# One projection tile for rope key and decay input, a rope rotation by writes to other partitions, running layernorm sums and bf16 decay logits in a decoder layer

## What was changed

The `krs` and `alr` projections are gone. One tile `kr` holds the 64 rope columns on partitions 0 to 63 and three copies of the 16 decay columns above them. VectorE makes the swapped half of the rope key by writing to other partitions (five operations where there were three). The weight blocks `BA` and `BQ` shrink from 512 to 384 columns. For ln2 of groups 0 to 2, the first six chunks are summed on VectorE (values and squares), and TensorE gets one matmul for the six. The decay logits become one bf16 matmul a head over 128 rows that hold high, middle and low parts; VectorE splits the weights once in the first group, and the latents once a group. In the output projection `wo` two tiles start together instead of four, and in the order of the latents `cstat` moves ahead of `q` 2.

```diff
--- before.py
+++ after.py
 PV_LNIN_G, PV_LNIN_B, PV_LN1_G, PV_LN1_B, PV_LN2_G, PV_LN2_B = 0, 8, 16, 24, 32, 40
-PV_BGATE, PV_GLAG, PV_QG, PV_KVG, PV_INVF, PV_ONE = 48, 64, 72, 75, 77, 78
+PV_BGATE, PV_GLAG, PV_QG, PV_KVG, PV_INVF, PV_ONE, PV_PART = 48, 64, 72, 75, 77, 78, 79
 
 BLOCKS = [
-    ('BA', 8, 512), ('BQ', 8, 512), ('KVK', 2, 1024), ('KVV', 2, 1024),
+    ('BA', 8, 384), ('BQ', 8, 384), ('KVK', 2, 1024), ('KVV', 2, 1024),
...
 
+LN_SUMMED = 6
 LN_PASSES = [(g, w, a) for g in range(NG) for w in (1, 2) for a in range(len(parts(g, w)))]
...
@@ -216,8 +217,6 @@
         T.tile(('cstat', g), 6)
         T.ring(('kr', g), 'F', F)
         T.tile(('qstat', g), 7)
-        T.ring(('krs', g), 'F', F)
-        T.ring(('alr', g), 'F', F)
         for h in range(8):
...
@@ -426,6 +428,10 @@
             ring = [16, 17, 18, 19, 36, 37]
             p = 8 * k + c
             return ring[2 * (p % 3)], ring[2 * (p % 3) + 1]
+
+        def in_sums(g, w, c):
+
+            return w == 2 and g + 1 < NG and c < LN_SUMMED
 
         GSQ = [[24, 25, 26, 27], [0, 1, 4, 5]]
 
...
@@ -565,18 +571,27 @@
                 k = LN_PASSES.index((g, w, a))
                 cols = parts(g, w)[a]
                 sums, squares = ('lnsum', g, w, a), ('lnsq', g, w, a)
+                first = LN_SUMMED - 1 if in_sums(g, w, 0) else 0
                 for c in chunks:
+                    if c < first:
+                        continue
                     s1, s2 = ln_pair(k, c)
-                    if c == 0:
+                    if c == first:
                         claim(*sums)
                         claim(*squares)
-                    pe.wait_ge(ln_in, 16 * k + 2 * c + 1)
-                    ins = e.matmul(T[sums][:, 0:cols.stop - cols.start], ONES[:, :], AR[:, s1, cols], start=(c == 0), stop=(c == 7))
+                    if first and c == first:
+                        pe.wait_ge(ln_sum_step, 5 * g + 5)
+                    else:
+                        pe.wait_ge(ln_in, 16 * k + 2 * c + 1)
+                    ins = e.matmul(T[sums][:, 0:cols.stop - cols.start], ONES[:, :], AR[:, s1, cols], start=(c == first), stop=(c == 7))
                     if c == 7:
                         ins.then_inc(T.fills(*sums), 1)
-                    pe.wait_ge(ln_in, 16 * k + 2 * c + 2)
-                    ins = e.matmul(T[squares][:, 0:cols.stop - cols.start], ONES[:, :], AR[:, s2, cols], start=(c == 0), stop=(c == 7))
-                    ins.then_inc(ln_in_used if c < 7 else T.fills(*squares), 1)
+                    if first and c == first:
+                        pe.wait_ge(ln_square_step, 5 * g + 5)
+                    else:
+                        pe.wait_ge(ln_in, 16 * k + 2 * c + 2)
+                    ins = e.matmul(T[squares][:, 0:cols.stop - cols.start], ONES[:, :], AR[:, s2, cols], start=(c == first), stop=(c == 7))
+                    ins.then_inc(ln_in_used if c < 7 else T.fills(*squares), 1 + first if c == first else 1)
 
             def trailing_stats(g, w, a, c):
 
...
@@ -604,17 +619,15 @@
                 if g > 0:
                     ln_stats(g - 1, 2, 0, [6, 7])
                 wq, s, n = weights('BQ', g)
-                pe.wait_ge(*((s, n) if g else (latent_in[1], 16)))
-                for i in range(3):
+                pe.wait_ge(s, n)
+                for i in range(2):
                     proj(('q', g, i), wq, i * 128, rb)
                 stat(('cstat', g), lat_sq, 5 * g, [5, 6])
+                proj(('q', g, 2), wq, 256, rb)
                 if g == 0:
                     pe.wait_ge(w_in[0], 16)
                 proj(('kr', g), wv, 0, rb)
                 stat(('qstat', g), lat_sq, 5 * g + 2, [7, 8, 9])
-                proj(('krs', g), wv, 128, rb)
-                pe.wait_ge(s, n)
-                proj(('alr', g), wq, 384, rb)
                 wv, s, n = weights('KVK', g)
                 pe.wait_ge(s, n)
                 for i in range(2):
...
@@ -753,13 +766,11 @@
                     branch_tile('my', g, c)
                     if c % 4 == 0:
 
-                        pe.wait_ge(wa_in, 16)
-                        pe.wait_ge(*T.done('alr', g))
+                        pe.wait_ge(z_weights, 4)
+                        pe.wait_ge(z_parts, 5 * g + 5)
                         for h in (c // 2, c // 2 + 1):
                             claim('z', g, h)
-                        for h in (c // 2, c // 2 + 1):
-                            rows = slice(32 * h, 32 * h + 32)
-                            e.matmul(T[('z', g, h)], WA2[rows, :], A4[rows, :], start=True, stop=True).then_inc(T.fills('z', g, h), 1)
+                            e.matmul(T[('z', g, h)], WZ[:, h * P:(h + 1) * P], AR[:, 17, :], start=True, stop=True).then_inc(T.fills('z', g, h), 1)
 
                 for pair in range(2):
                     heads = (2 * pair, 2 * pair + 1)
...
@@ -844,15 +855,12 @@
                             wv, s, n = weights(f'WOUT{c // 4}', g)
                             wvs.append(wv)
                             pe.wait_ge(s, n)
-                        if (a, c) == (0, 3):
-                            proj_together([('wo', g, i, 0) for i in range(4)], [(wvs[0], i * 128) for i in range(4)], [AR[:, 28 + k, :] for k in range(8)], 7, lambda k: (merged, 8 * g + k + 1), cols)
-                        if (a, c) < (0, 4):
+                        if (a, c) == (0, 1):
+                            proj_together([('wo', g, i, 0) for i in range(2)], [(wvs[0], i * 128) for i in range(2)], [AR[:, 28 + k, :] for k in range(8)], 7, lambda k: (merged, 8 * g + k + 1), cols)
+                        if (a, c) < (0, 2):
                             continue
                         proj(('wo', g, c, a), wvs[c // 4], c % 4 * 128, [AR[:, 28 + k, :] for k in range(8)], chunk_ready=lambda k: (merged, 8 * g + k + 1), cols=cols)
-                        if a:
-                            trailing_stats(g, 1, a, c)
-                        else:
-                            ln_stats(g, 1, 0, ((0,), (1, 2), (3,), (4, 5))[c - 4])
+                        trailing_stats(g, 1, a, c)
                 ln_stats(g, 1, 1, [6])
 
                 for hf in range(2):
...
@@ -1049,7 +1057,16 @@
                 for c in chunks:
                     s1, s2 = ln_pair(k, c)
                     act.wait_ge(*(T.done('wo', g, c, a) if w == 1 else T.done('f2', g, 1, c, a)))
-                    if 8 * k + c >= 3:
+                    if in_sums(g, w, c):
+                        if g == 0:
+                            act.wait_ge(rope_kept, 48)
+                        if c >= 2:
+                            act.wait_ge(ln_square_step, 5 * g + c - 1)
+                        e.activation(TMP[:, 4 + c % 2, cols], R32[:, c, cols], AF.Square).then_inc(ln_in, 2)
+                        continue
+                    if in_sums(g, w, 0):
+                        act.wait_ge(*T.full('lnsq', *LN_PASSES[k - 1]))
+                    elif 8 * k + c >= 3:
                         kk, cc = (k, c - 3) if c >= 3 else (k - 1, c + 5)
                         act.wait_ge(*(T.full('lnsq', *LN_PASSES[kk]) if cc == 7 else (ln_in_used, 7 * kk + cc + 1)))
                     e.activation(AR[:, s1, cols], R32[:, c, cols], AF.Copy).then_inc(ln_in, 1)
...
@@ -1099,19 +1116,21 @@
             for g in range(NG):
 
                 for i, key in enumerate((('c', g, 0), ('c', g, 1), ('q', g, 0), ('q', g, 1), ('q', g, 2))):
+                    if i == 4:
+                        if g > 0:
+                            act.wait_ge(*T.done('lnsq', g - 1, 2, 0))
+                            act.wait_ge(ff_h, 32 * g)
+                        rstd(('cstat', g), 256, rstd_ready, 1)
                     act.wait_ge(*T.full(*key))
                     if g > 0:
                         act.wait_ge(*T.full('f2', g - 1, 1, 7, 0))
                     e.activation(AR[:, 5 + i, :], T[key], AF.Square).then_inc(lat_sq, 1)
-                if g > 0:
-                    act.wait_ge(*T.done('lnsq', g - 1, 2, 0))
-                    act.wait_ge(ff_h, 32 * g)
-                rstd(('cstat', g), 256, rstd_ready, 1)
                 rstd(('qstat', g), 384, rstd_ready, 0)
                 if g == 0:
                     rope_sines(0, TMP[:, 3, :], TMP[:, 2, :])
-                act.wait_ge(*T.full('alr', g))
-                e.activation(A4[:, :], T[('alr', g)], AF.Identity, bias=pvc(PV_ONE), scale=1.0).then_inc(T.empties('alr', g), 1)
+                act.wait_ge(*T.full('kr', g))
+                act.wait_ge(z_parts, 5 * g)
+                e.activation(A4[64:128, :], T[('kr', g)][64:128, :], AF.Identity, bias=PV[64:128, PV_ONE:PV_ONE + 1], scale=1.0).then_inc(alr_kept, 1)
                 for h in KT_BY_ACT:
                     copy_out(KT[:, h, g * TG:(g + 1) * TG], ('kt', g, h))
                 if g == NG - 1:
...
@@ -1276,6 +1295,38 @@
                     dve.wait_ge(*T.done('o', g, p, hl))
```

(125 more changed lines are left out.)

## The computation

```python
def token_mixer(h, cos, sin, w_in, w_gla_a2, b_gla_a2, ...):
    q_g, k_g, v_g, r_g, a_lr, q_lat, kv_lat, gate_logits = jnp.split(h @ w_in, offsets, axis=-1)
    log_a = jax.nn.log_sigmoid((a_lr @ w_gla_a2 + b_gla_a2)) / GLA_TAU      # a_lr has 16 columns
    o_gla = gla_chunked(q_g, k_g, v_g, log_a)                               # gated linear attention
    y_gla = (rms_norm(o_gla) * silu(r_g)) @ w_o_gla
    q = rms_norm(q_lat, q_a_norm_g) @ w_q_b          # 8 heads, 128 + 64 rope
    c_kv = rms_norm(kv_lat[..., :256], kv_a_norm_g)
    k_rope = apply_rope(kv_lat[..., 256:], cos, sin) # 64 columns, shared by the heads
    k_nope, v = split(c_kv @ w_kv_b)
    y_mla = causal_attention(q, k_nope, k_rope, v) @ w_o_mla
    return (g_gla * y_gla + g_mla * y_mla) @ w_out

h = layer_norm(x)
h = layer_norm(ALPHA * h + token_mixer(h, ...))               # ln1
h = layer_norm(ALPHA * h + square(relu(h @ w_ff1)) @ w_ff2)   # ln2
```

## The kernel as it stood

| what | value |
|---|---|
| median of 3 runs | 1381.02 us (1380.62 to 1404.02) |
| profiled execution, its own time | 1385.06 us |
| its span on the slowest core (core 1) | 1383.3 us; the cores 1371.8 to 1383.3 |
| granted TensorE clock, mean of each core | 0.994 to 0.997 |
| TensorE (PE) busy | 1313.5 us, 95%, 8272 matmuls |
| VectorE (DVE) busy | 715.3 us, 52%, 1283 instructions |
| ScalarE (ACT) busy | 792.6 us, 57%, 1357 instructions |
| chain that ended last, by engine | PE 81%, ACT 6%, issue 5%, DVE 4%, DMA 3% |

### One profiled run, no edit

How to read it: one execution, slowest core, us unless ns; L and a number is a source line. 1 busy time by engine, 2 the same in 40 slices (tenths; PEclk the granted TensorE clock), 3 DMA queues, 4 the chain that set the end, 5 groups by cost and what they waited for, 6 DMA issues and landing times.

```text
span 1383.3 us, 24900 instructions; the slowest of 8 cores (1371.8 to 1383.3 us)
## 1 busy us (share of the span) xinstructions
PE 1313.5 (95%) x8272; PEld 660.8 (48%) x8272; DVE 715.3 (52%) x1283; ACT 792.6 (57%) x1357; POOL 83.9 (6%) x158
## 2 busy tenths in 40 slices
PE   5899999999999999999989999999999999999996
PEld 3444455444444547444434454744443444556455
DVE  7654558362674556545445355654544334556235
ACT  3676757133578675414467867541447877757135
POOL 1000000000000000000000000000000000000000
PEclk9999999999999999999999999999999999999998
DMA  9929779998755867999771586899977128676881
GB/s 163 168 36 152 123 130 189 190 183 178 128 163 104 144 114 145 204 189 175 136 164 62 100 147 112 155 204 179 174 140 152 45 62 146 117 134 123 152 153 62
DMA packets 46474, 193.47 MB, mean 140 GB/s; under 512 B 6032, under 2 KB 11408, under 8 KB 29200
## 3 DMA queue, kind: packets, MB, share of 16 engines
q0 software_dynamic: 25760, 153.10, 65.5%
q1 hardware_dynamic: 20160, 38.35, 9.0%
q10 hardware_dynamic: 432, 0.43, 0.1%
HBM read 329.49 MB, written 15.47 MB: 249 GB/s over the span
## 4 chain that ended last, share of the span: by engine, by line
PE 81%; ACT 6%; issue 5%; DVE 4%; DMA 3%; another core or an unknown queue 1%; DVEq 0%; ACTq 0%; SPq 0%; POOLq 0%
PE psb L480 52%; PE psb L492 4%; PE psb L781 4%; PE psb L697 4%; PE psb L678 4%; PE psb L516 3%; DMA ws<-wstream 2%; PE psb L676 2%; ACT AR L1133 2%; PE psb L727 1%; PE psb L578 1%; PE psb L574 1%; DMA AR<-x 1%; PE psb L712 1%; PE psb L762 1%
## 5 line engine op out<-in xcount | busy, mean ns | idle before, releaser
L480 PE MATMUL psb<-Rb,ws 128*128 128x512 bf16 x2096 | 471.7, 379 | 3.0 <-ACT TMP L1173 1.2
L480 PE MATMUL psb<-AR,ws 128*128 128x512 bf16 (+1 forms) x2000 | 390.2, 348 | 8.7 <-DMA ws<-wstream 2.8
L480 PEld LDWEIGHTS psb<-Rb,ws 128*128 128x128 bf16 x2096 | 202.5, 98 | 247.5 <-issue 16.0
L480 PEld LDWEIGHTS psb<-AR,ws 128*128 128x128 bf16 x2000 | 193.9, 98 | 187.9 <-issue 21.4
L1173 ACT ACTIVATE TMP<-psb 128x512 f32<-128x512 f32 x128 | 73.8, 602 | 204.4 <-PE psb L480 186.5
L1133 ACT ACTIVATE AR<-psb 128x1024 bf16<-128x1024 f32 (+1 forms) x144 | 139.0, 976 | 40.5 <-PE psb L676 38.7
L1626 POOL DMA_DIRECT2D ws<-wstream x148 | 78.6, 531 | 1247.0 <-PE psb L480 1084.5
L1579 DVE TENSOR_TENSOR AR<-TMP 128x512 bf16<-128x512 f32 x128 | 85.1, 687 | 68.0 <-ACT TMP L1173 68.0
L1055 ACT ACTIVATE AR<-R 128x256 bf16<-128x256 f32 (+1 forms) x104 | 47.6, 458 | 121.8 <-DVE R L1394 67.6
L697 PE MATMUL psb<-AR,V 64*128 64x512 bf16 (+3 forms) x640 | 91.4, 345 | 5.7 <-ACT AR L1133 4.7
L678 PE MATMUL psb<-AR,KT 64*128 64x512 bf16 (+3 forms) x640 | 83.8, 345 | 8.1 <-DVE TMP L1515 4.2
(11 more groups left out here) (170 smaller groups left out, 1573.4 us busy)
## 6 DMA issues: line engine op xcount, KB each, us to landing
ws<-wstream POOLq DMA_DIRECT2D x134, 1024.0 KB, 12.5
AR<-x_features SPq DMA_DIRECT2D x12, 512.0 KB, 51.6
h_spill<-AR SPq DMA_DIRECT2D x24, 256.0 KB, 22.9
out<-TMP SPq DMA_DIRECT2D x24, 256.0 KB, 2.8
R<-h_spill SPq DMA_DIRECT2D x24, 256.0 KB, 3.9
ws<-wstream POOLq DMA_DIRECT2D x7, 768.0 KB, 9.4
ws<-wstream POOLq DMA_DIRECT2D x10, 512.0 KB, 10.2
xin<-x SPq DMA_DIRECT2D x6, 512.0 KB, 14.1
```

The costliest lines, as they stand in the source:

```text
L480: ins = e.matmul(T[key][0:m, 0:cols.stop - cols.start], wv[:, kc, col0:col0 + m], rhs[kc][:, cols], start=(kc == 0), stop=(kc == n - 1))
```

## Forecast, written ahead of the run

TensorE was taken to bound most of the kernel, VectorE the stretch from the latents to the first scores. The terms +3 - 6.5 - 3.5 - 3 gave -10 us, so 1371 us, range 1360 to 1381.

## On the chip

The kernel now needs 0.67% more time.

The changed kernel takes 1389.04 us, the kernel before 1382.81 us in the same set of runs (medians of 20 executions each). The ratio is 1.0067, 95% interval 1.0048 to 1.0086, which would be 9 us. In some executions of either kernel a few cores run at a lower clock and the time is longer, so the plain comparison is that of the executions under 1395 us, 15 of the changed kernel with a median of 1388.57 us and 14 of the kernel before with 1381.59 us. So the change made the kernel 7 us slower, where 10 us faster was predicted.

A forecast was written before the change was run, and what follows sets the result against it.

The forecast's parts named there:

- VectorE sets the pace from the latents to the first scores: From the latents to the first scores, VectorE and not TensorE was said to bound, with 3.6 us of removed matmuls a group.
- That stretch costs 0 to 6 us, 3 likeliest: Latents to first scores: a net change of 0 to +6 us over four groups, +3 likeliest, despite 14 us of matmuls removed.
- a last key tile 1 us later in each group: Key tiles before the first scores: VectorE's copies come 1.3 us later, so the last key tile comes about 1 us later.
- the first score waiting instead of the second: Start of the scores: the shorter ring puts the last rope query into bank 0-1, so the first score waits; no separate size.
- Splitting the weights costs the first group 2 to 3 us: First group, latents to first scores: splitting the weights adds seven operations, some 2 to 3 us.
- Weights that arrive earlier return up to 1.5 us, once or twice: Latents to first scores: weights arriving earlier can return up to 1.5 us, once or twice.
- Running layernorm sums give 6.5 us back: Between f2 tiles: five layernorm pairs of 0.43 us in three groups give 6.5 us back, and VectorE keeps up.
- Two output tiles instead of four save 3 us: Output projection: claiming two wo banks instead of four avoids most of the 4.5 us gate-product wait, counted as 3 us saved.
- The decay logits save 3.5 us: Decay logits: the z matmuls fill 9.0 us, and in bf16 take about 3.5 us less.
- Splitting the latents hides behind the gate projections: At the gate projections: VectorE's splitting of the latents is hidden behind them; no cost was put into the sum.
- the terms away from the group starts: Outside latents to first scores, TensorE bounds and cuts count: layernorm sums -6.5, decay logits -3.5, output tiles -3 us.
- a slower end of 1389 us: Strongest slower case: the VectorE-bound stretch costs 3 us a group, 6 in the first; ln sums lost to waits; near 1389 us.

## Review

### Why the prediction was wrong

The main cause of the 7 us: the projection tile took 64 matmuls (13.8 us) out of a stretch where VectorE sets the pace, and made that stretch 16 us longer, with 2 us more in the attention of the first group. With that tile alone undone, everything else of the change kept, the kernel took 1371.92 us, 0.78% faster than before and 17 us faster than the changed one, with 13.8 us more work on TensorE.

Step by step:

1. *VectorE sets the pace from the latents to the first scores.* Right. With the separate projections put back, or with only three VectorE operations for the key, the time from the latents' statistics to the first value tile is the same 11.52 us in the last two groups. The removed matmuls had stood where TensorE would otherwise wait: for the scaled q latents (1.62 us), the rope key's bank (1.42 us) and a key tile's copy (1.21 us in the last group).

2. *That stretch costs 0 to 6 us, 3 likeliest.* This term failed: it measured +16 us in the group starts. Three things were in it.
   - The two operations more hold back the key's bank and the key copies. An operation on 64 or 32 partitions took 0.67 to 0.69 us, as one on 128 does. Predicted was a last key tile 1 us later in each group; with three operations instead of five (the exchange of the key's two halves and the copy of the key to the upper partitions left out) the stretch to the first value tile shrank by 1.6 to 2.0 us a group, some of it clock.
   - The shorter bank ring puts the last rope query in front of the first score. The prediction saw this, as the first score waiting instead of the second, and gave it no price of its own. With the ring moved on by two places in groups 1 to 3 each of them got 1.9 us shorter and the attention behind not a bit longer.
   - The clock was left out. In the last group waits of 1.62, 1.42 and 1.21 us stand within 8 us, and in the other groups waits of 0.36 to 2.95 us. In every group 3.4 to 6.8 us at half clock followed on every core, and in the last group of the slowest core the 16 value matmuls took 5.18 instead of 3.6 us. In the first group six cores fell to half clock once more at the first scores, which is the 2 us more in its attention. With 18 to 22 matmuls on constants in the waits of each group the value tiles ran at full clock again and the kernel took 1384.85 us: 4 us less with 76 matmuls more. The Trainium skill, page "TensorE: Matmul & The Clock Gate", section "A second HAM failure mode: psum-queue depth-cycling", describes a kernel whose cycling through PSUM banks leaves TensorE idle for short times, often enough to make the clock swing between its two levels. The trace agrees: the three waits of the last group are for banks, no wait before the value tiles of any group is longer than 2.95 us, and the granted clock fell to 0.69 in the value tiles.

   These prices overlap: the matmuls in the waits, the three operations and the moved ring gave 4, 9 (from two executions) and 8 us, together more than the 17 us that undoing all of it gave. How much of the clock's part each wait carries is not told apart.

3. *Splitting the weights costs the first group 2 to 3 us.* Not seen. With the projection tile undone and the splitting kept, the first group took 26.95 us from its latents' statistics to its first score; in the kernel before it was 26.96 us, with 1.73 us added for the latent projection that the change moved into this stretch.

4. *Weights that arrive earlier return up to 1.5 us, once or twice.* Right, on some cores: in the profiled executions the four slowest cores of the kernel before waited three or four times for weights, at most 1.5 us each and 1.9 to 3.0 us in all, and no core of the changed kernel did. With the old weight blocks and projections back seven cores waited again, 0.2 to 4.6 us in all. This hides part of the loss: the four cores that had not waited for weights went from spans of 1371.8 to 1374.8 us to 1382.8 to 1386.2 us.

5. *Running layernorm sums give 6.5 us back.* Right: the stretches with the MLP and ln2 are 6.7 us shorter in sum, and VectorE keeps up, as the six tiles of the last MLP projection that had sums between them now run in one piece of 20.88 us.

6. *Two output tiles instead of four save 3 us.* Right: 3.2 us from the gated attention's statistics to the first MLP tile, where the wait for the last gate products fell from 4.5 us to 1.1 us.

7. *The decay logits save 3.5 us.* Too much. The matmuls do save 5 us: a pair and its gap went from 1.06 to 0.43 us, eight times. But in each group a wait of about 1 us for ScalarE's gate exponentials appeared behind them (4.0 us in all), so that the stretch from the first logit to the gated attention's first statistics became only 0.6 us shorter over four groups.

8. *Splitting the latents hides behind the gate projections.* Wrong in the first group only, where the split stands ahead of two attention outputs instead of one. ScalarE's logarithm waited 6.18 us for the first of them, TensorE 1.83 us for the second, and the stretch grew by 2.3 us.

```profile
95.21 1.23 DVE L1296 TENSOR_TENSOR AR<-xin,TMP 128x1024 bf16<-128x1024 f32 x1
96.53 0.60 ACT L949 ACTIVATE TMP<-psb 128x512 f32<-128x512 f32 x1 [6.18 <-DVE AR L1296]
...
99.30 1.23 DVE L1296 TENSOR_TENSOR AR<-xin,TMP 128x1024 bf16<-128x1024 f32 x1 [2.86 <-ACT TMP L953]
...
100.67 0.59 PE L486 MATMUL psb<-AR,ws 128*128 128x512 bf16 x2 [1.83 <-DVE AR L1296]
```

That is the timeline of the changed kernel at the end of the first group's attention: the log waits for the output that VectorE makes only after the split, and the output projection waits for the next one. Steps 5 to 8 are read from the traces; none of these parts was undone by itself.

So the terms away from the group starts, -13 us predicted, came to about -11 us with the first group's end of attention in them, as the kernel with the tile alone undone shows (10.6 us faster than before), and the sign of the result was decided by the one stretch that had been priced as small. The forecast had named a slower end of 1389 us: 3 us more in each group start and 6 in the first, and the layernorm sums given back as waits. The time came out there partly by luck: the group starts did cost about that much, 2.7 to 4.7 us each, but the clock, which it did not name, had a part in that, and the layernorm sums were not given back.

### What to carry to other kernels

Before taking matmuls out of a stretch, look at what its end waits for. Here another engine's chain ended it, and the matmuls in the shadow of that chain cost nothing and kept the clock up. Count a tile less in a bank ring as a change of every tenant behind it, and check which read now stands ahead of the next stage's first tile. A merge that saves matmuls but adds operations to the pacing engine is to be priced on that engine, by operations and not by partitions (0.67 to 0.69 us for 32, 64 and 128 partitions here).

### What was not expected of the hardware

- Waits of only 1.62, 1.42 and 1.21 us, with TensorE busy between them, were followed by a granted clock at half for 3.4 us on all eight cores in the last group; in the other groups, with waits of 0.36 to 2.95 us, it was 3.4 to 6.8 us.
- It does not follow from the waits of one group alone. With the ring moved on by two places, the waits ahead of the value tiles of groups 2 and 3 were the same 1.62, 1.42 and 1.2 us on seven cores, and these kept full clock there. What decides it stays open.
- Filling waits with matmuls that nobody reads made the kernel 4 us faster.
